# A decoder trunk in split float32: matmul operands at multiples of 128 bytes, the split weights 64 bytes past one

**Profile.** The page is one execution under the profiler, slowest core; times in us unless marked ns, Lnnn a source line. Parts: engine busy times, 40 slices in busy tenths (PEclk is TensorE's granted clock), DMA queues, the critical chain, the costliest instruction groups (busy, mean ns, idle before and its releaser), DMA issues.

```text
span 1565.5 us, 19899 instructions
## 1 busy us (share of the span) xinstructions
PE 1520.1 (97%) x7210; PEld 1235.6 (79%) x7210; DVE 1181.7 (75%) x995; ACT 1006.5 (64%) x922; POOL 10.9 (1%) x52
## 2 busy tenths in 40 slices
PE   6889999999999899999999999999999999999997
PEld 6757888887987788878878878877887887887885
DVE  5576555545666688888888888888888888888887
ACT  5665444335564577777677767767767777776775
POOL 0000000000000000000000000000000000000000
PEclk9999999999999899999999999999999999999999
DMA  8314655555552399999989989989999998998993
GB/s 328 108 54 160 203 182 182 176 190 168 195 191 90 109 357 364 332 328 365 364 296 365 372 289 373 358 295 366 364 336 319 376 352 302 364 358 307 369 364 133
DMA packets 185198, 434.54 MB, mean 278 GB/s; under 512 B 10176, under 2 KB 10560, under 8 KB 184896
## 3 DMA queue, kind: packets, MB, share of 16 engines
q1 hardware_dynamic: 182208, 431.22, 77.1%
q10 hardware_dynamic: 2944, 2.70, 0.5%
HBM read 432.84 MB, written 1.05 MB: 277 GB/s over the span
## 4 chain that ended last, share of the span: by engine, by line
PE 90%; DVE 5%; ACT 2%; issue 1%; DMA 0%; DVEq 0%; ACTq 0%
PE bank L245 28%; PE bank L247 27%; PE bank L246 27%; DVE w_lo L210 2%; PE bank L1913 2%; PE bank L1946 2%; ACT w_hi L203 1%; PE bank L2009 1%; DVE h L1866 0%; DVE hnT_lo L331 0%; PE bank L1096 0%; PE bank L1510 0%; DVE hn L305 0%; DVE cqv L778 0%; PE bank L934 0%
## 5 line engine op out<-in xcount | busy, mean ns | idle before, releaser
L210 DVE TENSOR_TENSOR w_lo<-w_raw,w_hi 128x2048 fp32r<-128x2048 f32 (+1 forms) x407 | 928.1, 2288 | 259.3 <-ACT w_hi L203 258.4
L203 ACT ACTIVATE w_hi<-w_raw 128x2048 fp32r<-128x2048 f32 (+1 forms) x407 | 777.8, 1913 | 305.9 <-PE bank L247 303.8
L245 PE MATMUL bank<-w_hi,xT_hi 128*128 128x512 f32 x896 | 360.0, 402 | 3.0 <-DVE w_lo L210 2.2
L247 PE MATMUL bank<-w_hi,xT_lo 128*128 128x512 f32 x896 | 353.8, 395 | 0.0
L246 PE MATMUL bank<-w_lo,xT_hi 128*128 128x512 f32 x896 | 353.6, 395 | 0.0
L245 PEld LDWEIGHTS bank<-w_hi,xT_hi 128*128 128x128 f32 x896 | 168.1, 188 | 48.8 <-DVE w_lo L210 8.8
L247 PEld LDWEIGHTS bank<-w_hi,xT_lo 128*128 128x128 f32 x896 | 168.0, 187 | 40.9
L246 PEld LDWEIGHTS bank<-w_lo,xT_hi 128*128 128x128 f32 x896 | 168.2, 188 | 37.7
L245 PE MATMUL bank<-w_hi,hT_hi 128*128 128x512 f32 x448 | 178.9, 399 | 0.0
L246 PE MATMUL bank<-w_lo,hT_hi 128*128 128x512 f32 x448 | 177.0, 395 | 0.0
L247 PE MATMUL bank<-w_hi,hT_lo 128*128 128x512 f32 x448 | 176.8, 395 | 0.0
(11 more groups left out here) (280 smaller groups left out, 1308.4 us busy)
## 6 DMA issues: line engine op xcount, KB each, us to landing
w_raw<-in_moe_w_gate SPq DMA_DIRECT2D x112, 1024.0 KB, 6.4
w_raw<-in_moe_w_up SPq DMA_DIRECT2D x112, 1024.0 KB, 6.6
w_raw<-in_moe_w_down SPq DMA_DIRECT2D x112, 1024.0 KB, 6.3
w_raw<-in_hgrn_w_in SPq DMA_DIRECT2D x16, 1024.0 KB, 5.5
w_raw<-in_ffn_w_gate SPq DMA_DIRECT2D x14, 1024.0 KB, 5.1
w_raw<-in_ffn_w_up SPq DMA_DIRECT2D x14, 1024.0 KB, 5.1
w_raw<-in_ffn_w_down SPq DMA_DIRECT2D x14, 1024.0 KB, 4.9
w_raw<-in_mla_w_o SPq DMA_DIRECT2D x4, 1024.0 KB, 9.1
```

The lines of the kernel that those rows point to most:

```text
L203: nc.scalar.activation(w_hi[:, c % SPLIT, 0:n], w_raw[:, c % RAW, 0:n], ACT.Copy).then_inc(hi_ready, 1)
L210: nc.vector.tensor_tensor(w_lo[:, c % SPLIT, 0:n], w_raw[:, c % RAW, 0:n], w_hi[:, c % SPLIT, 0:n].bitcast(F32), ALU.subtract).then_inc(lo ...
L245: nc.tensor.matmul(o, a[0], b[0], start=start, stop=False)
L247: return nc.tensor.matmul(o, a[1], b[0], start=False, stop=stop)
```

**Timings so far.**

| what | before |
|---|---|
| time, median of 3 | 1569.2 us (1567.36 to 1570.62) |
| span of the profiled execution | 1565.5 us |
| PE (TensorE) busy | 1520.1 us, 97% |
| DVE (VectorE) busy | 1181.7 us, 75% |
| ACT (ScalarE) busy | 1006.5 us, 64% |
| 512-column matmuls with stationary xT, hT, hidT, hnT | 2,688, 1,344, 336, 1,056 |
| chain that ended last, three lines of `mm3` | 28%, 27%, 27% of the span |

**Task.**

```
def swiglu(t, w_gate, w_up, w_down):
    return (jax.nn.silu(t @ w_gate) * (t @ w_up)) @ w_down
...
    for i in range(DEPTH):
        hn = rms_norm(h, mix_norm[i])
        h = h + (mla_mixer(hn, ...) if i % 2 == 0 else hgrn2_mixer(hn, ...))
        hn = rms_norm(h, ffn_norm[i])
        h = h + (swiglu(hn, ...) if i % 2 == 0 else moe_ffn(hn, ...))
    return rms_norm(h, final_norm)
...
    for e in range(N_EXPERTS):
        y = y + gate[:, e:e + 1] * swiglu(t, w_gate[e], w_up[e], w_down[e])
```

**Patch.** The allocation helper takes an alignment. The tensors that TensorE reads are allocated at multiples of 128 bytes, and a tensor of 64 bytes per partition, read by nothing, is put ahead of `w_hi`, which with `w_lo` keeps the alignment of 32. No instruction is changed.

```diff
-    def sb(name, shape, dt=F32, where=None):
-        return (where or ctx).enter_context(nc.sbuf_tensor(name, shape, dt))
+    def sb(name, shape, dt=F32, where=None, align=32):
+        return (where or ctx).enter_context(nc.sbuf_tensor(name, shape, dt, align_bytes=align))
...
         w_raw = sb("w_raw", [P, RAW, CW])
+        skew = sb("skew", [P, 16])
         w_hi = sb("w_hi", [P, SPLIT, CW], F32R)
         w_lo = sb("w_lo", [P, SPLIT, CW], F32R)
...
-        hnT_hi = sb("hnT_hi", [P, KD, SEQ], F32R)
-        hnT_lo = sb("hnT_lo", [P, KD, SEQ], F32R)
+        hnT_hi = sb("hnT_hi", [P, KD, SEQ], F32R, align=128)
+        hnT_lo = sb("hnT_lo", [P, KD, SEQ], F32R, align=128)
...
-            hidT_hi = sb("hidT_hi", [P, 4 * FB, SEQ], F32R, where=ph)
-            hidT_lo = sb("hidT_lo", [P, 4 * FB, SEQ], F32R, where=ph)
+            hidT_hi = sb("hidT_hi", [P, 4 * FB, SEQ], F32R, where=ph, align=128)
+            hidT_lo = sb("hidT_lo", [P, 4 * FB, SEQ], F32R, where=ph, align=128)
...
-            xT_hi = sb("xT_hi", [P, KD, P], F32R, where=ph)
-            xT_lo = sb("xT_lo", [P, KD, P], F32R, where=ph)
+            xT_hi = sb("xT_hi", [P, KD, P], F32R, where=ph, align=128)
+            xT_lo = sb("xT_lo", [P, KD, P], F32R, where=ph, align=128)
...
-            hT_hi = sb("hT_hi", [P, 2, 4, P], F32R, where=ph)
-            hT_lo = sb("hT_lo", [P, 2, 4, P], F32R, where=ph)
+            hT_hi = sb("hT_hi", [P, 2, 4, P], F32R, where=ph, align=128)
+            hT_lo = sb("hT_lo", [P, 2, 4, P], F32R, where=ph, align=128)
```

More of the change, by code:

```diff
@@ L121, in trunk @@
         w_raw = sb("w_raw", [P, RAW, CW])
+        skew = sb("skew", [P, 16])
         w_hi = sb("w_hi", [P, SPLIT, CW], F32R)
         w_lo = sb("w_lo", [P, SPLIT, CW], F32R)
-        h = sb("h", [P, TT, D])
-        hn = sb("hn", [P, TT, D])
-        hnT_hi = sb("hnT_hi", [P, KD, SEQ], F32R)
-        hnT_lo = sb("hnT_lo", [P, KD, SEQ], F32R)
+        h = sb("h", [P, TT, D], align=128)
+        hn = sb("hn", [P, TT, D], align=128)
+        hnT_hi = sb("hnT_hi", [P, KD, SEQ], F32R, align=128)
+        hnT_lo = sb("hnT_lo", [P, KD, SEQ], F32R, align=128)
         gain = sb("gain", [P, 2, D])
@@ L440, in trunk @@
             krT = sb("krT", [P, SEQ], where=ph)
[L441 to L445, removed]
+            cT_hi = sb("cT_hi", [P, 5, SEQ], F32R, where=ph, align=128)
+            cT_lo = sb("cT_lo", [P, 5, SEQ], F32R, where=ph, align=128)
+            q_sb = sb("q_sb", [P, TT, HEADS * QD], where=ph, align=128)
+            qT = sb("qT", [QD, HEADS, SEQ], where=ph, align=128)
+            kT = sb("kT", [QD, HEADS, SEQ], where=ph, align=128)
             rot = sb("rot", [P, 4, HEADS * ROPE // 2], where=ph)
@@ L1128, in trunk @@
             AB = 3
[L1130 to L1135, removed]
+            qd = sb("qd", [P, HG, SEQ], where=ph, align=128)
+            kf = sb("kf", [P, HG, SEQ], where=ph, align=128)
+            g1 = sb("g1", [P, HG, SEQ], where=ph, align=128)
+            g2 = sb("g2", [P, HG, SEQ], where=ph, align=128)
+            g3 = sb("g3", [P, HG, SEQ], where=ph, align=128)
+            v = sb("v", [P, TT, D], where=ph, align=128)
             sg = sb("sg", [P, TT, D], where=ph)
@@ L1563, in trunk @@
             slot_i = sb("slot_i", [P, TT], where=ph)
-            onehot = sb("onehot", [P, TT, P], where=ph)
-            onehotT = sb("onehotT", [P, SEQ], F32R, where=ph)
-            xT_hi = sb("xT_hi", [P, KD, P], F32R, where=ph)
-            xT_lo = sb("xT_lo", [P, KD, P], F32R, where=ph)
+            onehot = sb("onehot", [P, TT, P], where=ph, align=128)
+            onehotT = sb("onehotT", [P, SEQ], F32R, where=ph, align=128)
+            xT_hi = sb("xT_hi", [P, KD, P], F32R, where=ph, align=128)
+            xT_lo = sb("xT_lo", [P, KD, P], F32R, where=ph, align=128)
             silu2 = sb("silu2", [P, 2, HALF], where=ph)
             hid2 = sb("hid2", [P, 2, HALF], where=ph)
-            hT_hi = sb("hT_hi", [P, 2, 4, P], F32R, where=ph)
-            hT_lo = sb("hT_lo", [P, 2, 4, P], F32R, where=ph)
-            y_hi = sb("y_hi", [P, D], F32R, where=ph)
-            y_lo = sb("y_lo", [P, D], F32R, where=ph)
+            hT_hi = sb("hT_hi", [P, 2, 4, P], F32R, where=ph, align=128)
+            hT_lo = sb("hT_lo", [P, 2, 4, P], F32R, where=ph, align=128)
+            y_hi = sb("y_hi", [P, D], F32R, where=ph, align=128)
+            y_lo = sb("y_lo", [P, D], F32R, where=ph, align=128)
             moe_const = sem("moe_const")
```

**Forecast.** TensorE was taken to bound the kernel; 28.8 us from aligned matmuls, 1 to 2 from transposes, less at most 3 for short matmuls and 2 for late loads, was summed to 27 to 28 us: 1,542 us, range 1,530 to 1,558.

**After the run.** Change in run time: +0.39%.

The changed kernel takes 1575.25 us (median of 5 runs, 1574.32 to 1576.97), the kernel before 1569.54 us in the same comparison (median of 5). The ratio is 1.0039 with an interval of 1.0026 to 1.0051: slower by 5.7 us, where a gain of 27 was forecast.

The account below looks back on a forecast made before the run.

Parts of the forecast that it names:

- TensorE's distance between starts is the price of the kernel: Whole kernel: TensorE, busy 97% of the span, sets the time as number of matmuls times the distance between their starts.
- The price of a stationary operand off its alignment: 512-column matmuls: a stationary operand (hidT, xT, hT) not at a multiple of 128 bytes costs 6.6 ns each.
- 64 bytes of offset on the weights should be harmless: Weights as moving operand: their place seems to cost at most 2 ns, judged by y_lo's 397 ns against xT's 395.
- The sum, 4,368 x 6.6 = 28.8 us: Matmuls with hidT, xT and hT (336 + 2,688 + 1,344): aligning them gains 6.6 ns each, 28.8 us, all on the path.
- taken off 2 us for such waits: Stretches where the loads or VectorE come late: 2 us subtracted from the gain.
- 1 to 2 us from the transposes: The moved transposes may bring a gain of 1 to 2 us.
- up to 3 given back by short matmuls: Fewer than 500 short matmuls with weights stationary: if 64 past is as bad there, at most 3 us lost.
- The loads did follow, as it said: Weight loads: a 1 MB chunk per 12 matmuls, 2.72 us after the change, asks 385 GB/s; the kernel's start shows 400.
- The way to the other side: Weights' offset costs every matmul reading them 6.6 ns; expert stage gains nothing, hnT and short matmuls lose; 1,580 us, slower 0.07.

**Why the prediction was wrong.**

**The main cause.** The change put the activations 64 bytes from the weights, counted within 256 (stationary minus moving operand), in every matmul of 512 columns that reads the weights. The 1,056 matmuls with hnT had a distance of 0 before and took 227.2 ns from start to start; with 64 they take 233.3, which is 6.4 us; 384 short matmuls gave 0.8 us back, and the kernel lost 5.7. The 4,368 with xT, hT and hidT had other distances, already at the slow level (233.1 to 233.4 ns), and went to one at the same level (233.2 to 233.3), so aligning them brought nothing. Moving hnT alone by 64 bytes in the kernel before gave it 233.4 ns and the kernel 1576.58 us against 1570.8; the changed kernel took 1575.25 against 1569.54. With the change's 64 bytes ahead of the weights kept, but the activations moved to the same place within 256 bytes, the kernel took 1545.79 us and the matmuls with hnT, xT, hT and hidT 226.8 to 227.7 ns.

**TensorE's distance between starts is the price of the kernel.** Right: it was busy 97% of the span before and after, and every run's time followed this distance.

**"The price of a stationary operand off its alignment."** This is the step that failed: the prediction took 6.6 ns per matmul to be what a stationary operand (hidT, xT, hT) pays for not beginning at a multiple of 128 bytes, so that aligning it would win them. Two rates had been read rightly, 226.7 ns with hnT and 233.3 with hidT, the weights being the moving operand in both. But with weights that stood in one place, a rule on the place of the stationary operand and a rule on the distance between the two give the same rows. The prediction took the first, and counted within 128 bytes, as the change did. A run against it: with the weights at 128 and the stationary tensors at 192 (hnT) or 64 (xT) within 256 bytes, both 64 past a multiple of 128, the two had 233.4 and 228.9 ns. The trace of the kernel before held a warning too. cT, 64 bytes past a multiple of 128 and -64 from the weights, ran at neither rate: nine starts in 2.06 us, 228.9 ns, a third level for which one price for being off 128 has no place.

```profile
43.59 0.39 PE L245 MATMUL bank<-w_hi,cT_hi 128*128 128x512 f32 x1
...
45.65 0.39 PE L245 MATMUL bank<-w_hi,cT_hi 128*128 128x512 f32 x1
```

**"64 bytes of offset on the weights should be harmless."** The prediction took this from y_lo, a moving operand off its alignment, whose record (397 ns) was only 2 ns longer than that of xT with aligned weights (395). But neither pair ran at the fast level (230.9 and 233.1 ns from start to start), so they could not show what is lost from it; and y_lo and its stationary operand onehotT begin at the same place within 256 bytes, so nothing was shifted between them. By itself the offset is indeed harmless, as the run shows in which the activations moved along with the weights (1545.79 us); with activations at multiples of 256 bytes it cost 28 us, which is 1575.25 against 1547.32 us with the 64 bytes taken out.

**The sum, 4,368 x 6.6 = 28.8 us.** In the changed kernel this term was nothing. It was mis-sized a little even where the gain is had: with all operands at multiples of 128 the kernel came to 1547.32 us, 22.6 less than before. The averages over the whole trace gave 5.4 ns for xT, 6.0 for hT and 6.6 for hidT, where nine starts had given 6.6 for all. The product, 2,688 x 5.4 + 1,344 x 6.0 + 336 x 6.6 = 24.8 us, leaves 2 us; TensorE waited 7.8 us for `w_lo` against 6.5 before, and the rest is not traced. The prediction had taken off 2 us for such waits. Its 1 to 2 us from the transposes rested on no row and did not come: those of hid had 108.7 ns from start to start in the changed kernel and 108.6 before. With 2 us off and up to 3 given back by short matmuls, its terms add up to anything from 24.8 to 28.8 us; 27 to 28 was a choice within that. The loads did follow, as it said: between 560 and 1,500 us, in the expert stage, they ran at 353 GB/s with full alignment against 345.

**The way to the other side.** It was named, with 0.07 for slower and 1,580 us: the offset costs every matmul that reads the weights 6.6 ns, so the expert stage gains nothing and hnT loses. For the matmuls of 512 columns the distance between starts moved that way, though not because weights off their alignment are dear. Its time was 5 us too high mainly because the short matmuls, with the weights as the stationary operand and 256 columns of hnT moving, did not lose: they went from 120.0 to 117.8 ns (383 differences), 0.8 us gained over 384 of them. The chance was too low, since hnT with hidT and xT did not tell the two readings apart.

**What to carry to other kernels.**

Where matmuls run back to back, read the distance between starts pair by pair and set it beside the addresses of both operands, not of one. Here the useful rule was that the moving and the stationary operand of the large matmuls begin at the same place within 256 bytes (tried with both at 128 and both at 192); padding that moves only one of the two spoils it. A difference between two groups in a trace names everything in which they differ: before it is put into a sum, ask which rules would give the same rows, and which of them the change keeps true.

**What was not expected of the hardware.**

- The distance within 256 bytes changed a 512-column matmul from 227 ns (0) to 229 (-64), 232.5 (+128) and 233.3 (+64), at the granted clock of 1.00, that is 2.4 GHz, in these stretches. The mean record of the weight load stayed at 188 to 190 ns in every run; here it is for xT in the changed kernel:

```profile
L248 PEld LDWEIGHTS bank<-w_hi,xT_lo 128*128 128x128 f32 x896 | 168.3, 188 | 40.9
```

- With roles turned (weights stationary, 256 columns of hnT moving) distance 0 was the slowest: 120.0 ns against 117.8 at +64 or -64 and 118.9 at 128. The timeline of the changed kernel shows it, nine starts in 1.06 us:

```profile
399.83 0.28 PE L248 MATMUL bank<-hnT_hi,w_lo 128*128 128x256 f32 x1
...
400.89 0.28 PE L248 MATMUL bank<-hnT_hi,w_lo 128*128 128x256 f32 x1
```

  The distance alone does not set this one. With 256 columns of cT moving, five of the kernels here have a distance of +64, yet most differences were 113 to 114 ns in four of them (the kernel before is one) and 117 to 119 in the fifth, where hnT alone had been moved. Why is left open.

- The Trainium skill, "SBUF — State Buffer", section "Operand start alignment", asks of an operand that it starts at a multiple of its element size, and says that this is about legality and not speed. All places used here keep to that, and their times differ by up to 6.6 ns.
- The Trainium skill, "SBUF — State Buffer", section "Who interferes with whom", gives TensorE two independent read ports, one for the moving operand and one for the weight load. The rows don't show ports. They show that the two operands' addresses matter together: hnT in one place (192) had 233.4 ns with weights at 128 and 227.2 with weights at 192. Whether it is the two reads that meet in memory was not tried and stays open.
- A distance of 0 was fast with both operands at 128 and both at 192 within 256 bytes; other places were not tried with the weights. y with onehotT, always at a distance of 0, gave 226.5 and 227.0 ns at these two, but 230.0 and 232.6 with both at 0 (weights at 192 and at 64), 231.7 with both at 64, and 230.9 and 231.3 with both at 96. These are 23 differences each, in steps of 10 ns. For this pair a distance of 0 was not enough, and why is left open.
